# Feed-forwards as one stream of seven-product blocks, with the down projection in it and the operand scaled once

## Chip, cores and metric

One Trainium2 chip, one core, float32 data. The metric is the device time of one execution in microseconds (us); times of a kernel are medians over several runs.

## What is computed

One step of a two-layer decoder for 512 prompt tokens and 8 tokens of running sequences, 520 columns in all, with 1024 features. Each layer is half a feed-forward, a mixer (latent attention in layer 0, a gated short convolution in layer 1) and half a feed-forward, so there are four feed-forwards:

```
def rmsnorm(x, g):
    xf = x.astype(jnp.float32)
    inv = lax.rsqrt(jnp.mean(xf * xf, axis=-1, keepdims=True) + EPS)
    return (xf * inv).astype(x.dtype) * g
def swiglu(h, wg, wu, wd):
    return (jax.nn.silu(h @ wg) * (h @ wu)) @ wd
...
        xp = xp + 0.5 * swiglu(rmsnorm(xp, norm_ffn1[i]), w_ffn1_gate[i], w_ffn1_up[i], w_ffn1_down[i])
```

wg and wu are 1024 x 2816, wd is 2816 x 1024. The mixers are outside the change.

## The kernel before, in words

**Numbers.** Every product is made of three matmuls: each float32 operand is split into a rounded part (hi, on ACT, `split_hi` L388 or `first_hi` L560 and its kin) and the rest (lo, on DVE, `split_lo` L397, `first_lo` L566), and hi*hi + hi*lo + lo*hi is added up in PSUM. A matmul has 128 x 128 weights and 260 columns, half of the 520; a PSUM bank takes one such half.

**A feed-forward** is two chunks of 11 tiles of 128 hidden features. The first tile of a chunk uses the unit buffers and is plain; of the others `KINDS` says C (plain) or S (seven products), in the order CCSSCSSCSS and SCSSCSSCSS. A plain tile (`plain_tile`) multiplies gate and up weights with all of h: 2 x 8 x 3 x 2 = 96 matmuls. In a seven-product tile (`block_tile` L810) the product of (gate, up) weights in two halves of the 1024 features with the tokens in two halves is made of seven half products (`half_product` L727) of 4 x 3 = 12 matmuls, 84 in all. It needs sums of weights, which GpSimd (POOL) makes (`weight_sums` L618, four adds of 128 x 512 per tile, L629 to L638), their splits (m4, m5, m63, m7; L588, L597, L606, L616), and sums of the operand, made once per feed-forward on DVE and ACT (`mix_diff` L645 to `mix_rest`) from x without its row factor inv. Each product has a bank; ACT copies one of them (`keep_m1` L888), and DVE adds them up (L1026 to L1050).

inv is multiplied in afterwards, on the gate (L997, L1041) and on the output (L1164). The hidden tile silu(gate) * up (L1007, L1013) is split into g_hi (ACT, L886) and g_lo (DVE, L1017). After its 11 tiles the down projection of the chunk runs plainly: 8 output tiles x 11 x 3 x 2 = 528 matmuls (`product` L407), scaled and added to x on DVE (L1164, L1167). In the second chunk each finished tile of x is published for the next stage: h_hi on ACT (L426), h_lo on DVE (L437), its square on ACT (L433), added to acc on DVE (L446).

**Order.** Each engine has its own instruction list, written out by hand: `plain_then_block`, `block_then_block`, `block_then_plain` and `block_then_down` interleave on ACT and DVE what a tile and the next one need. Split weights lie in a ring of six half tiles (`RING`), raw weights in four slots loaded by SyncE. Nothing is reordered at run time: an engine that waits holds up all that stands behind it.

**The opening of a feed-forward**: TensorE does the first unit, the matmul of the squares' sums, the second unit and two plain tiles; meanwhile DVE takes the reciprocal (L470), ACT the root (L475, which writes inv), and the operand's sums are made.

## Time and profile before

| | |
|---|---|
| median of 3 runs | 2437.41 us (2435.6 to 2437.86) |
| profiled execution, span | 2426.2 us (its own time isn't given; the median less the span is 11.2 us) |
| TensorE busy | 2371.8 us, 98% |
| DVE busy | 1543.2 us, 64% |
| ACT busy | 987.8 us, 41% |
| POOL busy | 344.5 us, 14% |
| HBM traffic | 194.27 MB read, 2.87 MB written |

PE is TensorE's matmuls, PEld its weight loads. A share is of the whole span, over stages with different limits; windows and timelines tell of single stretches. "A <- B" in a list of waits says that A sat idle until B was done.

### The profile page before, as it was taken

What the parts mean: (1) busy time and instruction counts of PE and PEld (TensorE: products, weight loads), DVE (VectorE), ACT (ScalarE), POOL (GpSimd) and SP (SyncE); (2) the same over time, 40 slices, a digit from 0 to 9 for tenths busy, and PEclk for the clock granted to TensorE, in tenths of its full rate; (3) what the DMA queues carried; (4) which work ended last, traced back from release to release, by engine and by line L of the source; (5) the groups of instructions that cost most, each with busy time, mean ns of one, the idle gap of its engine ahead of it and who ended that gap; (6) DMA issues with size and microseconds to landing.
All of it is one profiled execution on the core that took longest, in us unless ns stands there. A gap on an engine that the chain in (4) does not pass through costs nothing.

```text
span 2426.2 us, 47136 instructions
## 1 busy us (share of the span) xinstructions
PE 2371.8 (98%) x18561; PEld 2307.0 (95%) x18561; DVE 1543.2 (64%) x2361; ACT 987.8 (41%) x1926; POOL 344.5 (14%) x226
## 2 busy tenths in 40 slices
PE   7999999999999999999999999999999999999998
PEld 7999999875999999989999999999999999999998
DVE  7855865555555555547865767864765666874773
ACT  5422433464455555534432434432433224432431
POOL 1412410000000000000312410312310000331320
PEclk9999999999999999999999999999999999999999
DMA  4324324210211111203323323323333332323332
GB/s 125 104 82 118 88 85 126 90 37 26 62 34 50 47 46 44 62 10 87 97 89 111 94 84 102 96 83 109 98 88 104 88 90 87 94 85 115 89 88 79
DMA packets 373257, 199.76 MB, mean 82 GB/s; under 512 B 31680, under 2 KB 369686, under 8 KB 373064
## 3 DMA queue, kind: packets, MB, share of 16 engines
q1 hardware_dynamic: 372884, 197.03, 28.1%
q8 instruction: 126, 2.06, 0.4%
q14 instruction: 67, 0.55, 0.1%
q10 hardware_dynamic: 180, 0.11, 0.0%
HBM read 194.27 MB, written 2.87 MB: 81 GB/s over the span
## 4 chain that ended last, share of the span: by engine, by line
PE 89%; DVE 6%; issue 2%; ACT 2%; DMA 0%; SPq 0%; ACTq 0%; DVEq 0%; POOL 0%; POOLq 0%
PE ps L1960 16%; PE ps L412 15%; PE ps L416 14%; PE ps L414 14%; PE ps L733 7%; PE ps L734 7%; PE ps L735 7%; PE ps L1886 1%; PE ps L1749 1%; PE ps L1774 1%; PE ps L1898 1%; ACT sq L2244 1%; PE ps L1889 1%; PE ps L1773 1%; DVE mix_lo L680 0%
## 5 line engine op out<-in xcount | busy, mean ns | idle before, releaser
L401 DVE TENSOR_TENSOR w_lo<-raw,w_hi 128x512 fp32r<-128x512 f32 (+2 forms) x200 | 202.9, 1014 | 346.1 <-ACT w_hi L395 341.0
L395 ACT CAST w_hi<-raw 128x512 fp32r<-128x512 f32 (+2 forms) x200 | 174.0, 870 | 466.7 <-PE ps L416 413.1
L412 PE MATMUL ps<-g_hi,w_hi 128*128 128x260 f32 x1408 | 284.5, 284 | 0.3
L416 PE MATMUL ps<-g_hi,w_lo 128*128 128x260 f32 x1408 | 283.7, 283 | 0.0
L414 PE MATMUL ps<-g_lo,w_hi 128*128 128x260 f32 x1408 | 283.4, 283 | 0.0
L629 POOL TENSOR_TENSOR wsum<-raw 128x512 f32<-128x512 f32 x52 | 73.4, 1411 | 1206.2 <-DMA raw<-in_w_ffn_up 869.3
L412 PE MATMUL ps<-h_hi,w_hi 128*128 128x260 f32 x1168 | 236.9, 284 | 5.1 <-DVE h_lo L2596 2.2
L416 PE MATMUL ps<-h_hi,w_lo 128*128 128x260 f32 x1168 | 235.5, 283 | 0.0
L414 PE MATMUL ps<-h_lo,w_hi 128*128 128x260 f32 x1168 | 235.4, 283 | 0.0
L2007 ACT ACTIVATE ksq<-ps 128x384 f32<-128x384 f32 (+1 forms) x384 | 146.8, 456 | 196.6 <-PE ps L1960 196.6
L412 PEld LDWEIGHTS ps<-g_hi,w_hi 128*128 128x128 f32 x1408 | 216.9, 188 | 1.1 <-issue 1.1
L414 PEld LDWEIGHTS ps<-g_lo,w_hi 128*128 128x128 f32 x1408 | 217.5, 188 | 0.0
L416 PEld LDWEIGHTS ps<-g_hi,w_lo 128*128 128x128 f32 x1408 | 217.2, 188 | 0.0
L412 PEld LDWEIGHTS ps<-h_hi,w_hi 128*128 128x128 f32 x1168 | 180.4, 189 | 6.3 <-DVE h_lo L2596 2.4
L416 PEld LDWEIGHTS ps<-h_hi,w_lo 128*128 128x128 f32 x1168 | 180.7, 189 | 0.0
L414 PEld LDWEIGHTS ps<-h_lo,w_hi 128*128 128x128 f32 x1168 | 180.5, 189 | 0.0
L1960 PE MATMUL ps<-wuk_hi,latT_hi 128*128 128x384 f32 (+2 forms) x768 | 173.7, 334 | 6.3 <-DVE latT_lo L2078 2.9
L1960 PE MATMUL ps<-wuk_lo,latT_hi 128*128 128x384 f32 (+1 forms) x768 | 173.5, 334 | 0.0
L1960 PE MATMUL ps<-wuk_hi,latT_lo 128*128 128x384 f32 (+1 forms) x768 | 162.2, 319 | 0.0
L882 ACT ACTIVATE silu_t<-gate_t 128x520 f32<-128x520 f32 x88 | 56.4, 641 | 254.5 <-DVE gate_t L1041 164.9
L2086 DVE TENSOR_REDUCE kss<-ksq 128x8 f32<-128x1024 f32 x128 | 154.7, 1209 | 0.0
L733 PE MATMUL ps<-mix_hi,w_hi 128*128 128x260 f32 x520 | 148.3, 285 | 0.8 <-DVE w_lo L606 0.8
(416 smaller groups left out, 5989.1 us busy)
## 6 DMA issues: line engine op xcount, KB each, us to landing
raw<-in_w_ffn_gate SPq DMA_DIRECT2D x88, 512.0 KB, 3.9
raw<-in_w_ffn_up SPq DMA_DIRECT2D x88, 512.0 KB, 4.4
raw<-in_w_ffn_down SPq DMA_DIRECT2D x64, 448.0 KB, 3.8
raw<-in_w_ffn_down SPq DMA_DIRECT2D x64, 256.0 KB, 2.7
cache<-in_cache_latent SPq DMA_DIRECT2D x128, 128.0 KB, 2.0
raw<-in_w_conv_in SPq DMA_DIRECT2D x24, 512.0 KB, 3.8
raw<-in_w_o_attn SPq DMA_DIRECT2D x8, 512.0 KB, 4.2
cache<-in_cache_krope SPq DMA_DIRECT2D x128, 32.0 KB, 1.8
```

Source lines behind the costliest of these rows:

```text
L395: nc.scalar.copy(w_hi[:, un.half, 0:n] if dst is None else dst, src).then_inc(unit_hi_made, 1)
L401: nc.vector.tensor_tensor(w_lo[:, un.half, 0:n], src, w_hi[:, un.half, 0:n], ALU.subtract).then_inc(unit_lo_made, 1)
L412: nc.tensor.matmul(o[b], hi, mh[:, x0 + b * HALF:x0 + (b + 1) * HALF], start=start, stop=False)
L414: nc.tensor.matmul(o[b], hi, ml[:, x0 + b * HALF:x0 + (b + 1) * HALF], start=False, stop=False)
L416: mm = nc.tensor.matmul(o[b], lo, mh[:, x0 + b * HALF:x0 + (b + 1) * HALF], start=False, stop=stop)
L629: nc.gpsimd.tensor_tensor(wsum5[:, 0, :], u1, u2, ALU.add).then_inc(sums_made, 1)
L733: nc.tensor.matmul(o, hi[:, kc], mh(k), start=k == 0, stop=False)
L734: nc.tensor.matmul(o, hi[:, kc], ml(k), start=False, stop=False)
L735: mm = nc.tensor.matmul(o, lo[:, kc], mh(k), start=False, stop=k == KH - 1)
L1960: mm = nc.tensor.matmul(ps[:, o + e, 0:nn], x, wd[:, c, c0:c0 + nn], start=(c == 0 and q == 0), stop=(c == KC - 1 and q == 2))
L2007: ins = nc.scalar.activation(ksq[:, t % 2, c0:c0 + nn], ps[:, o + e, 0:nn], ACT.Square)
L2086: nc.vector.tensor_reduce(kss[:, s, t, :], ksq[:, t % 2, :].rearrange("p (h d) -> p h d", h=H), AX.X, ALU.add).then_inc(kss_made, 1)
```

## The change

A feed-forward becomes one stream of 34 blocks (`ORDER`): a unit (T), two plain tiles (C), 19 gated seven-product blocks (S) and 12 output blocks (D), in three groups of 8, 8 and 6 hidden tiles. Two hidden tiles, an even and an odd one, make a pair, the operand of the down projection; its set (7 x 260 columns: three as they are, M0 to M3 mixed) is made by `pair_mix` on DVE, rounded by `pair_hi` on ACT and completed by `pair_lo` on DVE. The four output blocks of a group each make two output tiles by seven products, over 4 pairs (3 in the last group), and stand one gated block into the next group; the last four stand at the end.

Per block four products, in the order M12's first, M63's first, M75's first and M4, go one after the other into one bank (A), and ACT copies the running sum after each of the first three (`keep_first`, `keep_second`, `keep_third`); TensorE waits for the copy before it goes on in that bank. A block has four banks, and two blocks take turns.

The operand is multiplied with gain and inv once, on DVE (`scaled_dve`), mixed on POOL (`mix_pool`), rounded on ACT (`set_hi`) and completed on DVE (`set_lo`). Gates of seven-product blocks are no longer scaled. POOL makes weight sums for the 31 seven-product blocks, four each, and also adds 12 first halves to x (`first_add`, 520 columns), 8 of 260 (`second_add`) and six squares to acc. DVE adds the rest (`tile_out`) and, in the last group, publishes two tiles per block. The loads of the down projection become loads of blocks; the bytes are the same.

The diff, cut to its core:

```diff
-CHUNK = NF // 2
-DOWN = (4, CHUNK - 4)
-PAIRS = CHUNK // 2
-ADDS = 6
+PAIRS = (4, 4, 3)
+BASES = (0, 8, 16)
+BLOCKS = 34
+LOADS = 2 * (BLOCKS - 1)
+PARTS = 260
+ADDS = 4
+EA, EB, OA, OB, M0, M2, M1, M3 = range(8)
+MIX = 8 * HALF
+SET = 7 * HALF
...
+        ORDER = ([("T", 0, 0), ("C", 0, 1), ("C", 0, 2)] + [("S", 0, y) for y in range(3, 8)] + [("S", 1, 0)]
+                 + [("D", 0, y) for y in range(4)] + [("S", 1, y) for y in range(1, 8)] + [("S", 2, 0)]
+                 + [("D", 1, y) for y in range(4)] + [("S", 2, y) for y in range(1, 6)] + [("D", 2, y) for y in range(4)])
+        SIZE = {"T": 0, "C": 6, "S": 8, "D": 8}
+        GATE, UP = 0, 2
+        M12, M63, M75, M4 = 0, 2, 4, 6
+        RING = 6
...
+                pool.wait_ge(part_lo_made, ahead.end(M75, 2))
+            nc.gpsimd.tensor_tensor(s5, u1, u2, ALU.add).then_inc(sums_made, 1)
+            pool.wait_ge(sums_made, 4 * bk.s + 1)
+            nc.gpsimd.tensor_tensor(s6, s5, g1, ALU.add).then_inc(sums_made, 1)
+            pool.wait_ge(sums_made, 4 * bk.s + 2)
+            nc.gpsimd.tensor_tensor(s3, s6, g2, ALU.add).then_inc(sums_made, 1)
+            nc.gpsimd.tensor_tensor(s7, u2, s6, ALU.subtract).then_inc(sums_made, 1)
...
+            for o, y in ((EA, k), (OA, k + KH)):
+                g = KD * GAIN[bk.stage] + y
+                ins = nc.vector.scalar_tensor_tensor(out=f[:, o * HALF:(o + 2) * HALF], in0=xT[:, y * T:(y + 1) * T],
+                                                     scalar=gain[:, g:g + 1], in1=inv[:], op0=ALU.mult, op1=ALU.mult)
+            ins.then_inc(scaled_made, 1)
...
+            pool.wait_ge(scaled_made, KH * at + k + 1)
+            first_mix(nc.gpsimd.tensor_tensor, f).then_inc(mix_made, 1)
+            pool.wait_ge(mix_made, done + 1)
+            nc.gpsimd.tensor_tensor(part(M1), part(M0), part(OA), ALU.subtract).then_inc(mix_made, 1)
+            pool.wait_ge(mix_made, done + 2)
+            nc.gpsimd.tensor_tensor(part(M3), part(M1), part(OB), ALU.add).then_inc(mix_made, 1)
...
+            nc.scalar.copy(hs[:, k, 0], scaled(at)[:, k % 2, HALF:]).then_inc(set_hi_made, 1)
+        def set_lo(dve, at, k):
+            dve.wait_ge(set_hi_made, own_sets(at, k + 1))
+            nc.vector.tensor_tensor(hs[:, k, 1], scaled(at)[:, k % 2, HALF:], hs[:, k, 0], ALU.subtract).then_inc(set_made, 1)
...
+            dve.wait_ge(hid_made, bk.t + 1)
+            pairs_read(dve, bk)
+            first_mix(nc.vector.tensor_tensor, mixes[:]).then_inc(pair_mixed, 1)
+            dve.wait_ge(pair_mixed, 3 * bk.pair + 1)
+            nc.vector.tensor_tensor(piece(M1), piece(M0), piece(OA), ALU.subtract).then_inc(pair_mixed, 1)
+            dve.wait_ge(pair_mixed, 3 * bk.pair + 2)
+            nc.vector.tensor_tensor(piece(M3), piece(M1), piece(OB), ALU.add).then_inc(pair_mixed, 1)
...
+            mix_pool(pool, at, 0)
+            mix_pool(pool, at, 1)
+            weight_sums(pool, blocks[at][3])
+            mix_pool(pool, at, 2)
+            mix_pool(pool, at, 3)
...
+                nc.gpsimd.tensor_tensor(xT[:, x0:x0 + T], xT[:, x0:x0 + T], gate_t[:], ALU.add).then_inc(first_added, 1)
...
+            for bk in blocks[at][3:]:
+                if bk.b + 1 < BLOCKS:
+                    weight_sums(pool, blocks[at][bk.b + 1])
+                elif more:
+                    for k in range(2, 6):
+                        square_add(pool, nc.gpsimd.tensor_tensor, n + 1, k)
+                if bk.out:
+                    first_add(bk)
+                    if bk.c < 2:
+                        second_add(bk)
+                    elif more and bk.d in (1, 2):
+                        square_add(pool, nc.gpsimd.tensor_tensor, n + 1, bk.d - 1)
...
+                half_product(bk, M12, A, EB, not late, True, rest).then_inc(part_used, 1)
+                half_product(bk, M12 + 1, B, OB, not late, True, rest).then_inc(part_used, 1)
+                pe.wait_ge(part_lo_made, bk.end(M63, 2))
+                pe.wait_ge(kept, 3 * bk.s + 1)
+                if bk.last_pair:
+                    half_product(bk, M63, A, M1, False, False, late)
+                    pe.wait_ge(set_made, pair_sets(at, PAIRS_ALL * (at + 1)))
+                half_product(bk, M63, A, M1, False, True, rest).then_inc(part_used, 1)
+                half_product(bk, M63 + 1, C, OA, not late, True, rest).then_inc(part_used, 1)
+                pe.wait_ge(part_lo_made, bk.end(M75, 2))
+                pe.wait_ge(kept, 3 * bk.s + 2)
+                half_product(bk, M75, A, M2, False, True).then_inc(part_used, 1)
+                half_product(bk, M75 + 1, E, M0, True, True).then_inc(part_used, 1)
+                pe.wait_ge(part_lo_made, bk.done)
+                pe.wait_ge(kept, 3 * bk.s + 3)
+                half_product(bk, M4, A, M3, False, True).then_inc(part_used, 2)
...
+                nc.scalar.copy(bk.first(), ps[:, bk.bank, 0:HALF]).then_inc(kept, 1)
...
+                m75_hi(act, bk)
+                if bk.last_pair:
+                    pair_hi(act, old, MIX_PART)
+                keep_first(bk)
+                m4_hi(act, bk)
+                if old.kind == "S" and old.odd and not bk.last_pair:
+                    pair_hi(act, old)
+                if shown:
+                    publish_hi(act, n + 1, k)
+                keep_second(bk)
+                if shown:
+                    square_act(act, n + 1, k)
+                if nxt:
+                    first_hi(act, nxt)
                 else:
+                    next_unit(0)
+                keep_third(bk)
+                if shown:
+                    publish_hi(act, n + 1, k + 1)
+                if nxt:
+                    m63_hi(act, nxt)
                 else:
+                    next_unit(1)
+                if bk.gated:
+                    silu(bk)
+                if shown:
+                    square_act(act, n + 1, k + 1)
...
+                after(old)
+                if pair:
+                    pair_mix(dve, old)
+                if bk.last_pair:
+                    pair_lo(dve, old, RAW_PART)
+                    pair_lo(dve, old, MIX_PART)
+                m75_lo(dve, bk)
+                second_made(bk)
+                m4_lo(dve, bk)
+                if pair and not bk.last_pair:
+                    pair_lo(dve, old)
+                if shown:
+                    publish_lo(dve, n + 1, k)
+                first_begun(bk)
+                if nxt:
+                    first_lo(dve, nxt)
+                elif Unit(u0 + 2).n < LAST_UNIT:
+                    split_lo(dve, Unit(u0 + 2))
+                first_made(bk)
+                up_made(bk)
+                if nxt:
+                    m63_lo(dve, nxt)
+                elif Unit(u0 + 3).n < LAST_UNIT:
+                    split_lo(dve, Unit(u0 + 3))
+                if shown:
+                    publish_lo(dve, n + 1, k + 1)
...
+            scale_gate(own[0])
+            scaled_dve(dve, at, 0)
+            plain_hid(own[0])
+            scaled_dve(dve, at, 1)
+            scale_gate(own[1])
+            first_lo(dve, own[2])
+            set_lo(dve, at, 0)
+            scaled_dve(dve, at, 2)
+            set_lo(dve, at, 1)
+            scaled_dve(dve, at, 3)
+            up_lo(dve, own[2])
+            set_lo(dve, at, 2)
+            plain_hid(own[1])
+            first_lo(dve, own[3])
+            pair_mix(dve, own[1])
+            set_lo(dve, at, 3)
+            scale_gate(own[2])
+            pair_lo(dve, own[1])
+            m63_lo(dve, own[3])
```

Not shown are the splits m63, m75 and m4 of each block (1024, 1024 and 512 columns in wide blocks, 768, 768 and 384 in the last group's output blocks), of the kind of the old ones, `hid` (two DVE operations of 260 columns), and on DVE the four adds of 260 columns of each block, each with one operand in PSUM (`second_made`, `first_begun`, `first_made`, `up_made`).

## Rows read from the trace of the kernel before

**Rows 1.** The page: span, and each engine's busy us, share and instructions.

```profile
span 2426.2 us, 47136 instructions
...
PE 2371.8 (98%) x18561; PEld 2307.0 (95%) x18561; DVE 1543.2 (64%) x2361; ACT 987.8 (41%) x1926; POOL 344.5 (14%) x226
```

**Rows 2.** Windows: us, then busy us of PE, PEld, DVE, ACT, POOL; clock; DMA.

```profile
1131.63:1497.83 366.20, 364.48 (x3020) 363.00 (x3019) 256.31 (x330) 140.16 (x204) 85.20 (x52) 1.00 0.33 95
1715.00:1751.00 36.00, 36.00 (x302) 35.92 (x301) 29.43 (x41) 14.37 (x23) 16.50 (x10) 1.00 0.32 91
```

**Rows 3.** Waits of TensorE from 1484 to 1860: us, times, longest.

```profile
PE ps L733 <- DVE w_lo L606: 0.8, 1, 0.8
PE ps L412 <- DVE x_lo L578: 0.5, 1, 0.5
PE ps L412 <- DVE h_lo L437: 0.4, 1, 0.4
```

**Rows 4.** Timeline of TensorE: start, length, line, operands.

```profile
1699.78 0.40 PE L412 MATMUL ps<-h_hi,w_hi 128*128 128x260 f32 x2
...
1706.98 0.28 PE L733 MATMUL ps<-h_hi,x_hi 128*128 128x260 f32 x1
...
1709.87 0.28 PE L733 MATMUL ps<-mix_hi,w_hi 128*128 128x260 f32 x1
```

**Rows 5.** Timeline of DVE, same columns, in a window of seven-product tiles.

```profile
1174.52 1.22 DVE L606 TENSOR_TENSOR w_lo<-wsum,w_hi 128x1024 fp32r<-128x1024 f32 x1
...
1176.59 0.69 DVE L1017 TENSOR_TENSOR g_lo<-hid_t,g_hi 128x520 fp32r<-128x520 f32 x1
1177.64 2.30 DVE L568 TENSOR_TENSOR w_lo<-raw,w_hi 128x1024 fp32r<-128x1024 f32 x1 [0.36 <-ACT w_hi L564]
...
1180.31 0.42 DVE L1034 TENSOR_TENSOR gate_t<-up_t,ps 128x260 f32<-128x260 f32 x1
...
1181.52 2.03 DVE L578 TENSOR_TENSOR w_lo<-raw,w_hi 128x1024 fp32r<-128x1024 f32 x1
1183.47 1.78 DVE L1041 TENSOR_TENSOR gate_t<-gate_t,inv 128x520 f32<-128x520 f32 x1
...
1186.00 0.70 DVE L1007 TENSOR_TENSOR hid_t<-up_t,silu_t 128x520 f32<-128x520 f32 x1
```

**Rows 6.** Timeline of POOL in the same window: the four sums of a tile.

```profile
1177.57 1.29 POOL L629 TENSOR_TENSOR wsum<-raw 128x512 f32<-128x512 f32 x1 [6.51 <-DMA raw<-in_w_ffn_up]
1178.93 2.16 POOL L633 TENSOR_TENSOR wsum<-wsum,raw 128x512 f32<-128x512 f32 x1
1181.17 1.30 POOL L635 TENSOR_TENSOR wsum<-wsum,raw 128x512 f32<-128x512 f32 x1
1182.42 2.27 POOL L638 TENSOR_TENSOR wsum<-raw 128x512 f32<-128x512 f32 x1
```

**Rows 7.** Groups by form: line, operation, count, busy us, mean ns, idle before.

```profile
L629 POOL TENSOR_TENSOR wsum<-raw 128x512 f32<-128x512 f32 x52 | 73.4, 1411 | 1206.2 <-DMA raw<-in_w_ffn_up 869.3 <-DVE w_lo L597 219.8 <-DVE x_lo L597 117.1
...
L588 DVE TENSOR_TENSOR w_lo<-raw,w_hi 128x512 fp32r<-128x512 f32 x36 | 24.5, 681 | 1.5 <-ACT w_hi L584 1.5
...
L891 ACT COPY up_t<-ps 128x260 f32<-128x260 f32 x52 | 19.0, 366 | 0.0
...
L437 DVE SCALAR_TENSOR_TENSOR h_lo<-xT,gain,h_hi 128x520 fp32r<-128x520 f32 x24 | 18.2, 760 | 20.6 <-ACT h_hi L426 20.6
```

**Rows 8.** Timeline around the opening of the third feed-forward: ACT, then TensorE.

```profile
1501.27 0.64 ACT L475 ACTIVATE inv<-sq 128x520 f32<-128x520 f32 x1 [0.92 <-DVE sq L470]
1501.82 1.04 ACT L564 CAST w_hi<-raw 128x1024 fp32r<-128x1024 f32 x1
...
1525.22 0.28 PE L733 MATMUL ps<-h_hi,w_hi 128*128 128x260 f32 x1
```

**Rows 9.** The page's DMA issues: size, and median us to landing.

```profile
raw<-in_w_ffn_up SPq DMA_DIRECT2D x88, 512.0 KB, 4.4
```

1161 lines of the change are left out of this document (531 added, 630 removed).

## The prediction

> **What bounds the kernel now.** I read the page first: the matrix engine is busy 98% of the span, the vector engine (DVE) 64%, GpSimd (POOL) 14% [rows 1]. Then the windows: in the 366.2 us between the reciprocals of two neighbouring feed-forwards TensorE works 364.48 us at a granted clock of 1.00, the higher of its two levels [rows 2]. The waits say the same: in one feed-forward TensorE waits three times, 1.7 us together [rows 3]. So a feed-forward is worth its matmuls. Their pitch is in the timeline: 60 matmuls of whole tiles in 7.20 us and the 24 of two half products in 2.89 us, 0.1204 us each in both forms [rows 4]. (The 0.28 us of a row is its length; rows overlap.) The 3012 matmuls that the code issues per feed-forward give 362.6 us, which leaves 3.6 us.
>
> **Removed.** Before: 9 plain tiles of 96 matmuls, 13 seven-product tiles of 84, and a down projection of 2 x 8 x 11 x 6 = 1056, 3012 in all. After: 3 plain tiles (288), 19 gated blocks of 84 (1596), 8 output blocks of 84 and 4 of 63 (924), 2808 in all. The 204 that go are worth 24.6 us per feed-forward, 98.2 us in four. Nothing else that goes is on TensorE's path: the multiplication by inv (L1041), the rounding of the hidden tile and its rest (L886, L1017) and the three adds of L1034 to L1050 lie beside the matmuls.
>
> **What it costs: the port that two engines share.** In a window of paired seven-product tiles, the same subtraction of 1024 columns takes 1.22 us at 1174.52 and 2.30 us at 1177.64, just after a POOL sum has begun at 1177.57 [rows 5, 6]. The next sum, issued at 1178.93 while that subtraction runs, takes 2.16 us and not 1.29. So an operation that reads two SBUF tiles waits until the other engine's is through, both ways. An add with a PSUM operand (L1034, 0.42 us at 1180.31) runs under that same sum and isn't held up. From the rows: a POOL sum of 512 columns holds the port for 1.15 us (2.30 - 1.22, plus the 0.07 by which it was ahead), a DVE operation for its row less 0.14 us (1.08 for 1024 columns). The Trainium skill (SBUF — State Buffer, Who interferes with whom) states this as an exclusive lock held for the whole instruction; what the whole rows as holds would give is the last rival.
>
> Now I count the port's demand per feed-forward after the change. DVE's holds: 0.28 us for 260 columns, 0.55 for 520, 0.54 for 512, 1.08 for 1024 [rows 5, 7]; by the slope between 512 and 1024, 0.81 for 768 and 1.92 for the 1820 columns of a pair's set. POOL is only seen at 512 columns; an add of 260 lies between half of that and the whole, and I take the proportion (hold 0.6, row 0.75 with its wait), since DVE's rows follow it. A gated block needs three splits of 1024, one of 512 and the first half of hid: 4.06, times 19 = 77. The 11 pairs need 0.55 + 0.28 + 0.28 + 1.92 = 3.0 each, 33. Output blocks: 8 x 3.8 and 4 x 3.1 = 43. The opening (plain splits, eight scalings, four sets) 18, publishing and the rest 8. Together 179 us. POOL's: four sums per block, 4.6 for 27 blocks and 3.5 for the 4 narrow ones, 138; adds into x 12 x 1.17 + 8 x 0.6 = 19; six squares 7; the mixing of the operand 9. Together 173 us, against 60 now (52 sums in four feed-forwards [rows 7]: 13 x 4 x 1.15). The sum is **352 us for a feed-forward whose matmuls would take 338**. No engine alone is over the line: DVE's own work is about 264 us (256.31 now, collisions included [rows 2]) and POOL's about 200.
>
> **A pair of gated blocks, step by step.** TensorE needs 168 x 0.1204 = 20.2 us. The buffers of the four sums are free once m75_lo has read them, and m75_hi needs the fourth sum, so the order closes into a loop. From the end of m75_lo of the odd block: sum 1.2, m4_lo 0.55, sum 1.2, first_lo 1.1, sum 1.2, m63_hi on ACT 1.05 (the fourth sum beneath it), m63_lo 1.15, hid 0.75, pair_mix 1.55, m75_lo 1.1: 10.85. Then with the set of the pair: sum 1.2, m4_lo 0.55, sum 1.2, pair_lo 1.95, sum 1.2, first_lo 1.1, sum 1.2, m63_lo 1.15, hid 0.75, m75_lo 1.1: 11.4. The loop is 22.3 us, 2.0 over TensorE. It reaches TensorE in two places: keep_third waits on ACT for pair_lo, with m63_hi, silu and the next m75_hi behind it, and the last product (M4) waits for keep_third since it adds to the bank that is copied; and first_lo of the next block comes late. With three runs of gated blocks, the first pair of each at half price: 3 x 1.0 + 6 x 2.0 = **15 us**. The bounds: 0 if TensorE hides it, 20 if every one of ten pairs pays 2.0.
>
> **Opening.** Inv is ready at 1501.91 and the first seven-product tile begins at 1525.22 [rows 8], 23.3 us later; with the wait at k = 3 there are 24.4. POOL's order is mix, mix, four sums, mix, mix. It starts 2.0 us after inv (gate scaling, two scalings): 4 x 2.85 + 5.3 = 16.7 us, then set_hi (ACT, 1.7 for 1820 columns, as its 1.04 for 1024 [rows 8]) and set_lo 1.95 of the last set. That is 22.4 without a collision. DVE's port work before it is 11.6 us; at two thirds met, 7.7 us, the set is 5.7 late: **6 us**, between 0 and 12.
>
> **Output blocks.** The eight wide ones have port demand of 3.8 + 6.4 = 10.2 us against 10.1 of matmuls; first_add stands behind the sums of the next block, and keep_first waits for it: 0.4 each, **3 us** (0 to 8). The four narrow ones have 7.6 us of matmuls and about 10.2 of port (publish_lo on DVE, first_add and a square on POOL): 2.6 each, of which work done ahead hides some, **8 us** (4 to 12); in the last feed-forward nothing is published, 2 there. **Handover:** x of tiles 6 and 7 is complete after fifth square, first_add and tile_out, then h_hi and h_lo, one operation of 520 columns each: some 6 us after the last matmul, of which the 36 matmuls of k = 0 to 5 cover 4.3: **2 us**, none in the last. DMA moves the same bytes, and a slot is free about 5 us before its next use against landings of 4.4 us [rows 9] of a unit: nothing. The chained bank itself costs a copy of 0.37 us [rows 7] under a half product of 1.44 us: nothing while ACT is free. The other stages keep their orders: nothing.
>
> **Sum.** 15 + 6 + 3 + 8 + 2 = 34 us against 24.6 gained: +9.4 in each of three, and 26 - 24.6 = +1.4 in the last; 29.6 us in all. The profiled execution has a span of 2426.2 us, which becomes 2455.8; the median of the runs is 11.2 us above it (2437.41), which I carry along: **2467 us**.
>
> **Rivals.** *The forecast*, the port and the loops on it come out ahead of the matmuls, between 2440 and 2500: chance 0.54.
> *The port packs well* (the other side: faster). Place: the same loop, the two engines filling each other's gaps nearly without loss. Then a feed-forward takes the port's 352 us plus some 8 of the opening in which nobody can use it, 360 against 366.2: 2437 - 25 = 2412. It decides once collisions and dependent gaps add under 2% to the demand (366/360). For it: POOL can run under DVE's PSUM adds, some 84 us of them. Against: in the busy stretch 1176.59 to 1186.60 holds fill 4 x 1.15 and 3.8 of DVE's, 8.4 of 10.0 us [rows 5, 6]. Chance 0.21.
> *TensorE stays the bound.* If my holds are too long by a tenth, only the opening and the handover pay: 2437 - 98 + 4 x 8 = 2371, at best 2345. For it: only 1.7 us of waits now, though DVE is 29.43 of 36 us busy beside 16.50 of POOL [rows 2, 3]. Against: those tiles come two and then a plain one, in which POOL rests. Chance 0.10.
> *The waits add up.* ACT's fixed order (keep_second behind pair_hi of 1.7 us, kept waits in each block) stalls TensorE besides the port; at 45 us per feed-forward, 2437 + 4 x 20.4 = 2519. Chance 0.12.
> *Whole rows as holds.* With 1.29 and 1.22 us in place of 1.15 and 1.08 the demand is 194 + 202 = 396, plus 8; 404 - 366.2 in four is +151, 2588 us. Rows 5 and 6 speak against it: the waiting engine is let in 0.14 us before the other's row ends. Chance 0.03. It is the skill's rule read literally.
>
> **How the numbers follow.** The prediction is the likeliest case. The range 2385 to 2515 takes in the forecast, the well packed port and half of the adding waits; it leaves out the TensorE bound, the literal lock and the far end. The forecast's own range is 2440 to 2500. A measurement of this kernel can tell 0.2%, some 5 us, from no change. Faster by more: 0.21 + 0.10 = 0.31. Within it: 0.05, the low edge of the forecast. Slower: 0.64.
>
> **What would show it.** Right: 2808 matmuls per feed-forward, at 0.12 us; TensorE's busy share down to some 90% and waits of it for ACT (gate_t, mixes) and DVE (w_lo, x_lo, hs) of 25 to 35 us per feed-forward; POOL's sums averaging over 1.7 us and DVE's splits over 1.6; pairs of gated blocks 22 us apart, the narrow output blocks about 10 each; a gap before the first block of about 6 us. Wrong: gated blocks at 10.1 us without waits of TensorE, or a granted clock other than 1.00.

## The result, and the profile after

The changed kernel takes 2544.58 us (median of 4 runs) against 2436.51 us before (4 runs): a ratio of 1.044, 95% interval 1.042 to 1.046. It is slower by 108 us where 29.6 were forecast, and outside the range.

The page of the changed kernel, the lines that answer to [rows 1], and then windows between the reciprocals of neighbouring stages (columns as in [rows 2]): the second feed-forward, and the third up to the convolution's:

```profile
span 2543.5 us, 47588 instructions
...
PE 2337.7 (92%) x17745; PEld 2234.6 (88%) x17745; DVE 1947.0 (77%) x2594; ACT 1235.5 (49%) x2234; POOL 1101.3 (43%) x660
```

```profile
1170.87:1564.09 393.22, 352.76 (x2814) 342.70 (x2813) 356.47 (x387) 202.28 (x281) 277.34 (x162) 0.99 0.31 89
1564.09:1964.40 400.31, 356.54 (x2833) 346.51 (x2832) 357.40 (x390) 200.95 (x279) 277.14 (x162) 0.98 0.31 88
```

The matmuls did fall: 2814 rows, where [rows 2] has 3020. But the stretch is 393.22 us, not 366.20. DVE is busy 356 us of it and POOL 277, where the holds had promised about 264 and 200; most of the difference is time in which an operation's row is open and it waits for the other engine: in memset_sums below, where POOL reads nothing for its sums, DVE is busy 286 us of a period. So 70 of the 92 us are such waiting, and DVE's own work was put up to 20 us too low. TensorE's waits in the third feed-forward (us, times, longest), against three before [rows 3]:

```profile
PE ps L932 <- ACT mixes L1012: 19.1, 10, 5.8
PE ps L532 <- DVE w_lo L661: 6.5, 1, 6.5
PE ps L932 <- ACT gate_t L995: 5.3, 12, 1.0
PE ps L932 <- ACT gate_t L999: 4.1, 11, 0.9
PE ps L932 <- DVE w_lo L671: 2.5, 2, 1.7
PE ps L932 <- DVE hs L788: 1.7, 1, 1.7
PE ps L932 <- DVE hs L747: 1.5, 1, 1.5
```

**Where the span's 117.3 us come from** (the same instruction in both traces, e.g. the reciprocals at 1131.63, 1497.83, 1865.42, 2056.10 before and 1170.87, 1564.09, 1964.40, 2154.40 after): first feed-forward 31.5, attention 7.7, second 27.0 (393.2 - 366.2), third 32.7, convolution -0.7, last 19.0. The first matmul of attention, at 395.8 and 427.3, parts the first two. The 117.3 are 9 more than the 108 between the medians because the profiled execution of the kernel before was a short one: wherever it ran again, its span lies 1.8 or 1.9 us under its own time, not the 11.2 of the table before, so that execution took some 2428 us against a median of 2436.51.

**Inside a feed-forward**, `keep_first`, ACT's first copy in each block, is a clock. In the timeline of ACT it starts at 1639.48, 1652.45 and 1662.12:

```profile
1639.48 0.38 ACT L995 COPY gate_t<-ps 128x260 f32<-128x260 f32 x1
...
1648.15 0.38 ACT L1012 COPY mixes<-ps 128x260 f32<-128x260 f32 x1 [3.24 <-DVE pairs L788]
...
1652.45 0.36 ACT L995 COPY gate_t<-ps 128x260 f32<-128x260 f32 x1
```

A block in which the pair just finished is mixed and split (I call it a pair's block) takes 13.0 us, the next one 9.7: 22.6 for two, where their matmuls need 20.2. This repeats in every feed-forward to 0.1 us. Wide output blocks take 10.6 (11.0 the first). What fills a pair's block is in the timelines of DVE and POOL:

```profile
1641.78 1.22 DVE L681 TENSOR_TENSOR w_lo<-wsum,w_hi 128x1024 fp32r<-128x1024 f32 x1
1642.91 0.42 DVE L1117 TENSOR_TENSOR gate_t<-gate_t,ps 128x260 f32<-128x260 f32 x1
1643.25 1.75 DVE L692 SCALAR_TENSOR_TENSOR x_lo<-raw,x_hi 128x512 fp32r<-128x512 f32 x1
1644.92 3.14 DVE L788 TENSOR_TENSOR pairs<-mixes,pairs 128x1820 fp32r<-128x1820 f32 x1
...
1648.32 1.96 DVE L651 TENSOR_TENSOR w_lo<-raw,w_hi 128x1024 fp32r<-128x1024 f32 x1
```

```profile
1643.17 1.28 POOL L705 TENSOR_TENSOR wsum<-raw 128x512 f32<-128x512 f32 x1 [4.73 <-DVE w_lo L681]
1644.52 1.63 POOL L707 TENSOR_TENSOR wsum<-wsum,raw 128x512 f32<-128x512 f32 x1
1646.23 2.96 POOL L709 TENSOR_TENSOR wsum<-wsum,raw 128x512 f32<-128x512 f32 x1
1649.15 2.26 POOL L710 TENSOR_TENSOR wsum<-raw,wsum 128x512 f32<-128x512 f32 x1
```

m4_lo (L692) has 0.68 us to do (L588 of [rows 7]) and takes 1.75 because a sum began 0.08 us ahead of it; pair_lo (L788) takes 3.14 for 2.05; keep_third (L1012) stands 3.24 us on ACT for it, and TensorE 1.5 us for keep_third. POOL itself is idle for 4.73 us before, held by m75_lo (L681).

### The profile page after: what moved, and what is told of

Its sections match the earlier page's. It is cut to its first block, busy times and chain, and to the rows that moved or that the text cites. A ratio compares the mean times of both kernels' runs of the same rounds, so it can differ in the third digit from the quotient of the medians.

```text
span 2543.5 us, 47588 instructions
## 1 busy us (share of the span) xinstructions
PE 2337.7 (92%) x17745; PEld 2234.6 (88%) x17745; DVE 1947.0 (77%) x2594; ACT 1235.5 (49%) x2234; POOL 1101.3 (43%) x660
## 4 chain that ended last, share of the span: by engine, by line
PE 44%; POOL 19%; DVE 15%; issue 13%; ACT 7%; DMA 0%; DVEq 0%; SPq 0%; POOLq 0%; ACTq 0%
PE ps L2023 15%; PE ps L932 4%; POOL xT L827 4%; PE ps L532 4%; DVE pairs L788 4%; PE ps L536 4%; PE ps L534 4%; POOL wsum L710 3%; POOL wsum L705 3%; PE ps L934 3%; PE ps L933 3%; POOL wsum L709 3%; POOL wsum L707 3%; ACT pairs L782 2%; DVE mixes L728 1%
## 5 line engine op out<-in xcount | busy, mean ns | idle before, releaser
L932 PE MATMUL ps<-hs,w_hi 128*128 128x260 f32 x1512 | 434.7, 287 | 59.5 <-ACT mixes L1012 41.2
L933 PE MATMUL ps<-hs,w_hi 128*128 128x260 f32 x1512 | 427.3, 283 | 0.0
L934 PE MATMUL ps<-hs,w_lo 128*128 128x260 f32 x1512 | 427.2, 283 | 0.0
L932 PEld LDWEIGHTS ps<-hs,w_hi 128*128 128x128 f32 x1512 | 284.3, 188 | 75.7 <-issue 61.8
L933 PEld LDWEIGHTS ps<-hs,w_hi 128*128 128x128 f32 x1512 | 285.4, 189 | 0.0
L934 PEld LDWEIGHTS ps<-hs,w_lo 128*128 128x128 f32 x1512 | 284.8, 188 | 0.0
L710 POOL TENSOR_TENSOR wsum<-raw,wsum 128x512 f32<-128x512 f32 (+1 forms) x124 | 269.7, 2175 | 0.0
L932 PE MATMUL ps<-hs,x_hi 128*128 128x260 f32 x728 | 208.7, 287 | 29.4 <-ACT mixes L1012 11.7
L709 POOL TENSOR_TENSOR wsum<-wsum,raw 128x512 f32<-128x512 f32 (+1 forms) x124 | 225.7, 1820 | 9.7
L932 PE MATMUL ps<-pairs,w_hi 128*128 128x260 f32 x720 | 207.3, 288 | 20.1 <-ACT gate_t L995 9.2
L933 PE MATMUL ps<-hs,x_hi 128*128 128x260 f32 x728 | 205.7, 283 | 0.0
L934 PE MATMUL ps<-hs,x_lo 128*128 128x260 f32 x728 | 205.5, 282 | 0.0
L933 PE MATMUL ps<-pairs,w_hi 128*128 128x260 f32 x720 | 203.7, 283 | 0.0
L934 PE MATMUL ps<-pairs,w_lo 128*128 128x260 f32 x720 | 203.3, 282 | 0.0
L651 DVE TENSOR_TENSOR w_lo<-raw,w_hi 128x1024 fp32r<-128x1024 f32 (+1 forms) x80 | 167.5, 2093 | 39.3 <-ACT w_hi L647 39.3
L707 POOL TENSOR_TENSOR wsum<-wsum,raw 128x512 f32<-128x512 f32 (+1 forms) x124 | 184.7, 1490 | 9.7
```

What stands on the lines that cost most here:

```text
L651: nc.vector.tensor_tensor(ring(LO, bk, M12, 2), bk.raw_row(0), ring(HI, bk, M12, 2), ALU.subtract).then_inc(part_lo_made, 2)
L707: nc.gpsimd.tensor_tensor(s6, s5, g1, ALU.add).then_inc(sums_made, 1)
L709: nc.gpsimd.tensor_tensor(s3, s6, g2, ALU.add).then_inc(sums_made, 1)
L710: nc.gpsimd.tensor_tensor(s7, u2, s6, ALU.subtract).then_inc(sums_made, 1)
L932: nc.tensor.matmul(o, hi[:, kc], mh[:, xc], start=start and k == 0, stop=False, skip_group_check=goes_on)
L933: nc.tensor.matmul(o, hi[:, kc], ml[:, xc], start=False, stop=False, skip_group_check=goes_on)
```

## The experiments

Each is an edit of the changed kernel. "Period" is the time from the second feed-forward's reciprocal to the third's (393.2 in the changed kernel, 338.1 of it matmuls), "two blocks" the time from keep_first to keep_first over a pair's block and its neighbour (22.6). short_sums, memset_sums, copy_sums and three_sums leave sums of the weights out, short_adds leaves out most columns of DVE's adds of a PSUM bank; they compute something else and only measure time. Every kernel of the table ran once, and the kernel before took 2423.55 to 2439.28 us beside them, so the period is the sharper reading; attention, whose code is unchanged, also varies by up to 10 us from kernel to kernel (735.8 to 745.4).

| run | period | two blocks | time |
|---|---|---|---|
| short_sums | 357.3 | 20.3 | 2399.1 |
| memset_sums | 357.5 | 20.3 | 2404.1 |
| copy_sums | 374.5 | 21.4 | 2461.8 |
| three_sums | 384.2 | 22.2 | 2503.3 |
| five_sums | 421.2 | 24.5 | 2653.9 |
| short_adds | 396.8 | 22.8 | 2554.6 |
| up_lo_early | 393.3 | 22.6 | 2544.0 |
| opening_both | 393.1 | 22.6 | 2544.8 |
| keep_third_free | 393.3 | 22.6 | 2545.3 |
| free_and_opening | 392.9 | 22.6 | 2544.2 |
| pair_lo_first | 393.3 | 22.6 | 2543.3 |
| two_buffers | 409.4 | 24.4 | 2597.2 |
| two_buffers_late | 387.0 | 22.0 | 2508.4 |
| pairs_later | 384.4 | 21.6 | 2511.9 |
| pairs_and_opening | 385.3 | 21.6 | 2513.7 |
| conv_weights_first | 393.1 | 22.6 | 2539.9 |

### Is it the port?

**short_sums.**

```diff
+            u1, u2, g1, g2, s5, s6, s3, s7 = [z[:, 0:8] for z in (u1, u2, g1, g2, s5, s6, s3, s7)]
```

> The changed kernel, but each of the four weight sums of a block on POOL is made for 8 of its 512 (384) columns; waits and order stay, and the rest of the summed tiles holds zeros (this leaves the sums out). Port theory (POOL's sums and DVE's operations hold one port in turn, and the loop of sums runs through it): a feed-forward falls from 393 us to its 338 us of matmuls plus what is left of opening and handover, 5 to 10 us, so 343 to 350 between two reciprocals, and the whole to some 2340 to 2380 us; m4_lo's row falls from 1.75 to 0.70 us and pair_lo's from 3.14 to 2.05. Waits without a port (ACT's order, pair_lo ahead of keep_third): every even block still pays its 2.8 us, a feed-forward stays over 370 and the whole over 2450.

**memset_sums.**

```diff
-            nc.gpsimd.tensor_tensor(s5, u1, u2, ALU.add).then_inc(sums_made, 1)
+            nc.gpsimd.memset(wsum75[:, 0:2 * w], 0.0).then_inc(sums_made, 1)
...
```

> The changed kernel, but each weight sum on POOL is a memset of 1024 columns: about as long (some 1.1 us by the slope of the rows of 64 and 128 columns), it reads nothing (this leaves the sums out). If it is the two operands read from SBUF on both engines that exclude each other, DVE's rows come to their lone values (0.70 for m4_lo, 1.2 for the splits, 2.05 for pair_lo), POOL's rows are all alike, and the time comes to within 10 us of the kernel with short sums, 2340 to 2390 us. If any POOL operation on SBUF holds the port, or if it is the plain length of the four sums in the loop that counts, it stays at 2480 to 2550 us.

**copy_sums.**

```diff
-            nc.gpsimd.tensor_tensor(s5, u1, u2, ALU.add).then_inc(sums_made, 1)
+            nc.gpsimd.tensor_copy(wsum75[:, 0:2 * w], bk.raw_row(1)).then_inc(sums_made, 1)
...
```

> The changed kernel, but each weight sum on POOL is a copy of 1024 columns from the raw weights (this leaves the sums out): one tile read from SBUF where the sum reads two and the memset none. If a single operand read holds the port like two do, m4_lo and pair_lo are stretched again (1.4 to 1.75 and about 3 us) and the time is 2480 to 2600 us, by the length of the copy; if only two operands do, DVE's rows stay at their lone values and the time at 2400 to 2410 as with the memsets. I expect the first.

Groups of POOL by form in memset_sums, then in copy_sums (count, busy us, mean ns):

```profile
L705 POOL MEMSET wsum<- 128x1024 f32 x108 | 103.2, 956 | 503.9 <-DVE w_lo L681 360.6 <-DVE x_lo L681 143.3
```

```profile
L710 POOL COPY wsum<-raw 128x1024 f32<-128x1024 f32 x108 | 203.9, 1888 | 0.0
L709 POOL COPY wsum<-raw 128x1024 f32<-128x1024 f32 x108 | 179.0, 1657 | 6.7
```

And DVE and POOL in a pair's block of memset_sums:

```profile
1561.59 0.69 DVE L692 SCALAR_TENSOR_TENSOR x_lo<-raw,x_hi 128x512 fp32r<-128x512 f32 x1
1562.19 2.05 DVE L788 TENSOR_TENSOR pairs<-mixes,pairs 128x1820 fp32r<-128x1820 f32 x1
...
1564.49 1.22 DVE L651 TENSOR_TENSOR w_lo<-raw,w_hi 128x1024 fp32r<-128x1024 f32 x1
```

```profile
1561.48 0.95 POOL L705 MEMSET wsum<- 128x1024 f32 x1 [7.53 <-DVE w_lo L681]
1562.49 0.96 POOL L707 MEMSET wsum<- 128x1024 f32 x1
1563.51 0.95 POOL L709 MEMSET wsum<- 128x1024 f32 x1
1564.40 0.96 POOL L710 MEMSET wsum<- 128x1024 f32 x1
```

Four memsets run right under m4_lo and pair_lo, and none of the six is stretched. A copy, undisturbed 1.04 us (0.09 longer than the memset) and reading one tile, brings the stretching back: m4_lo 1.48, pair_lo 2.88, its own rows 1.9 and 1.7 on the mean. So it is POOL's reading of SBUF beside a DVE operation with two SBUF operands, not its writing and, with a copy only 0.09 us longer than the memset, hardly its length; with the memsets two blocks go from 22.6 to TensorE's own 20.3 us, the period from 393.2 to 357.5. The Trainium skill (SBUF — State Buffer, Who interferes with whom) says just this: a DVE instruction with two SBUF inputs contends with a GpSimd instruction that reads SBUF, not with one that only writes it. These runs agree (2461.8 against 2404.1 us; periods 374.5 against 357.5). The copy's time is below the 2480 to 2600 us that were expected, its rows are as expected.

The expected period of 343 to 350 us (and 2340 to 2380 or 2390 in all) was missed, though: 357.5 - 338.1 = 19.4 us of a period stay without any sum on the port. TensorE's waits over that period of memset_sums:

```profile
PE ps L532 <- DVE w_lo L661: 3.0, 1, 3.0
PE ps L932 <- DVE w_lo L681: 2.8, 1, 2.8
PE ps L932 <- DVE hs L747: 2.2, 1, 2.2
PE ps L932 <- DVE hs L788: 1.7, 1, 1.7
PE ps L932 <- DVE w_lo L671: 1.6, 1, 1.6
...
```

The starts of its matmuls place them: gaps of 7.3 us in the opening, 2.7 where the last pair's set is made right ahead of its use (hs L788 among them), some 6 in the narrow blocks and the handover.

### Demand, or its order?

**three_sums** and **five_sums** change the demand, **short_adds** the time in which the port is free of DVE.

```diff
-            nc.gpsimd.tensor_tensor(s7, u2, s6, ALU.subtract).then_inc(sums_made, 1)
+            nc.gpsimd.tensor_tensor(s7[:, 0:8], u2[:, 0:8], s6[:, 0:8], ALU.subtract).then_inc(sums_made, 1)
```

> The changed kernel with the fourth sum (s7) made for 8 columns only (this leaves it out): one sum less per block. With five sums a gated pair took 24.5 us, with four 22.6, with none that reads SBUF 20.25, which is TensorE's own pace. Port theory: 0.83 us of a pair for each microsecond of sums, so 2.3 us less demand give 20.7 us a pair; wide output blocks from 10.6 to 10.15; a feed-forward falls by 17 to 25 us, 2450 to 2480 us in all. If it is the length of the chain sums, m63_hi, m63_lo, m75_hi, m75_lo that counts, then only what stands behind the fourth sum moves (m75_hi): the even block falls by at most 1 us, 2510 to 2530 us.

```diff
             if ahead:
+                pool.wait_ge(part_lo_made, ahead.end(M63, 2))
...
+            nc.gpsimd.tensor_tensor(s3, u1, u2, ALU.add).then_inc(sums_made, 1)
...
+            if ahead:
                 pool.wait_ge(part_lo_made, ahead.end(M75, 2))
+            nc.gpsimd.tensor_tensor(s7, u2, s6, ALU.subtract).then_inc(sums_made, 1)
             nc.gpsimd.tensor_tensor(s5, u1, u2, ALU.add).then_inc(sums_made, 1)
...
```

> The changed kernel with one more sum per block (u1 + u2 is made twice): the first three sums need only the buffer of m6 and m3, so they begin after m63_lo of the block before instead of after m75_lo; POOL's idle time of 3.1 and 4.7 us ahead of the sums goes. Port alone sets the pace (each microsecond of demand counts): 27 more sums of 1.15 us per feed-forward are 31 us more demand, so slower by 10 to 30 us per feed-forward, 2590 to 2660 us. The loop sets the pace (the sums of the next block wait for m75_lo of this one, and port waits only stretch the loop): the loop is cut, gated pairs go from 22.6 to 20.5 to 21.5 us, 10 to 20 us less per feed-forward, 2470 to 2510 us. Neither (pair_lo ahead of keep_third): 2535 to 2550.

```diff
-                nc.vector.tensor_tensor(gate_t[:, HALF:], gate_t[:, HALF:], bank(bk, 1), ALU.add).then_inc(added, 1)
+                nc.vector.tensor_tensor(gate_t[:, HALF:HALF + 8], gate_t[:, HALF:HALF + 8], bank(bk, 1)[:, 0:8], ALU.add).then_inc(added, 1)
...
```

> The changed kernel with DVE's four adds and subtractions of a PSUM bank per block cut to 8 of 260 columns (this leaves them out), 0.41 to some 0.1 us each: 2.4 to 2.8 us of DVE's time per gated pair that needs no port. If a pair's 22.6 us are DVE's own order, filled with its work and its waits for the port (it idles 0.8 us of a pair), a pair falls to TensorE's 20.2 and a feed-forward by some 25 us: 2440 to 2465 us. If the port's demand alone is the limit (20.3 us a pair by the holds, plus losses), these adds are where POOL has the port undisturbed, and taking them away gives nothing: 2525 to 2545 us.

One sum less frees the wide output blocks (10.6 to 10.1 us, as expected) but a pair's block only falls from 13.0 to 12.2: 22.2 and not 20.7 us. The second theory had that block (0.8 us, at most 1), neither had the time, 2503.3 us. My reading, not tested by itself: what counts most is the three sums that run while m4_lo, pair_lo and first_lo are due, and a fourth behind them costs a pair less. One sum more, begun earlier, cost 28.0 us a period. This run changes two things at once: two_buffers below starts its sums about as early without adding one and costs 16.2, and TensorE's clock fell too (below). Taking 2.4 us of DVE's own time per pair away gave nothing (396.8, even 3.6 us more, and 2554.6 us, above both expected ranges). DVE then idles more for ACT's rounding of the third sum (L667, 153.3 us in 80 waits for the gate weights alone); that POOL also lost the stretches in which DVE didn't want the port is argued. So the plain load of DVE is excluded as the bound, though DVE looked full.

**keep_third_free** and **pair_lo_first** test the wait that the trace names as the largest.

```diff
-                    act.wait_ge(set_made, pair_sets(at, bk.pair))
+                    if bk.odd:
+                        act.wait_ge(set_made, pair_sets(at, bk.pair))
+                    else:
+                        act.wait_ge(pair_mixed, 3 * bk.pair - 2)
```

> The changed kernel with one wait weakened: keep_third of an even gated block, which writes the piece EA of the mixes, waits for the pair's first mix (the last reader of EA) and no longer for pair_lo. It is what TensorE waits 1.6 us for in every even block (58.8 us in 37 waits). Chain theory: that wait is the cost, so it goes, even blocks come from 12.9 to some 11.3 us, 9 times 1.6 = 14 us per feed-forward less, some 2485 to 2495 us. Port theory: POOL and DVE have as much to do on the port as before and the order on DVE is the same, so the wait only moves to the next one in the loop (gate_t, first_lo, m63_lo): a gain of 0 to 5 us per feed-forward, 2525 to 2545 us.

```diff
-                m4_lo(dve, bk)
                 if pair and not bk.last_pair:
                     pair_lo(dve, old)
+                m4_lo(dve, bk)
```

> The changed kernel with two neighbours on DVE exchanged: pair_lo stands ahead of m4_lo. Port demand is the same. If pair_lo's lateness ahead of keep_third is what even blocks pay for, it ends about 1.3 us earlier (it needs pair_hi, 0.4 us later than m4_lo begins now) and even blocks fall by 1.0 to 1.3, some 10 us per feed-forward, 2500 to 2510 us. If the loop over the port is the cost, the pair stays at 22.6 us and the time at 2535 to 2550.

Both gave 393.3. In keep_third_free TensorE's waits for the mixes (58.8 us in 37 over the whole changed kernel) have left the head of the list, and these stand there:

```profile
PE ps L932 <- DVE w_lo L651: 35.7, 23, 1.7
PE ps L932 <- DVE x_lo L651: 30.0, 19, 1.8
```

first_lo stands behind pair_lo on DVE. In pair_lo_first the wait of 1.6 us splits into 1.1 and 0.7, for m4_lo (L692) and first_lo (L651). The wait that the list showed as the largest was only the last of several with nearly the same end.

**two_buffers** and **two_buffers_late** keep the demand and move the sums. A second buffer for two of the four sums takes turns with the first, and both runs also have the weak wait of keep_third_free, which alone gave nothing; the second run adds the last two lines.

```diff
+                wsum75b = sb("wsum75b", [P, 2 * W], F32, r)
...
-                pool.wait_ge(part_lo_made, ahead.end(M75, 2))
+                if ahead.at != bk.at:
+                    pool.wait_ge(part_lo_made, ahead.end(M75, 2))
+                else:
+                    pool.wait_ge(part_lo_made, ahead.end(M63, 2))
...
+                if bk.b > 4 and blocks[bk.at][bk.b - 2].kind == "S" and blocks[bk.at][bk.b - 2].odd:
+                    pool.wait_ge(pair_mixed, 3 * blocks[bk.at][bk.b - 2].pair + 3)
```

> The changed kernel with a second buffer for the sums s7 and s5 (in 4 KB that lie unused behind the pairs), used by turns, and the weak wait of keep_third that alone gave nothing. The four sums of the next block now begin after m63_lo instead of after m75_lo; nothing is added to the port's demand. If the loop (sums wait for m75_lo, m63_hi waits for the third sum, the next m75_lo for both) sets the pair's 22.6 us: 20.3 to 21.3 us a pair, a feed-forward 12 to 20 us shorter, 2465 to 2500 us. If what counts is how often a DVE operation on the path meets a sum (five sums, which also began early, stretched the three small mixes from 0.43 to 1.29 us each and gave 24.5 us a pair): the mixes are met again, and the pair stays at 22 to 23.5 us, 2535 to 2580.

> As the run before, but the sums of the block after a finished pair begin only behind the pair's three mixes on DVE (before m75_lo still). Loop theory: a little worse than with the earliest start, 2475 to 2505. Meeting theory: the mixes are spared, only m75_lo of those blocks can meet a sum, and the even-numbered ahead blocks gain their 1.9 us: 21.0 to 22.0 us a pair, 5 to 14 us per feed-forward less, 2490 to 2525 us, and better than the earliest start.

Begun as early as possible, the sums made the kernel slower by 16.2 us a period; behind the mixes, faster by 6.2. The timeline of DVE in two_buffers, then in two_buffers_late: the three mixes and m75_lo after them.

```profile
1662.15 1.34 DVE L742 TENSOR_TENSOR mixes<-mixes 128x520 f32<-128x520 f32 x1
1663.53 1.40 DVE L786 TENSOR_TENSOR mixes<-mixes 128x260 f32<-128x260 f32 x1
1664.97 1.41 DVE L788 TENSOR_TENSOR mixes<-mixes 128x260 f32<-128x260 f32 x1
1666.30 2.28 DVE L684 TENSOR_TENSOR w_lo<-wsum75b,w_hi 128x1024 fp32r<-128x1024 f32 x1
```

```profile
1617.96 0.70 DVE L744 TENSOR_TENSOR mixes<-mixes 128x520 f32<-128x520 f32 x1
1618.70 0.43 DVE L788 TENSOR_TENSOR mixes<-mixes 128x260 f32<-128x260 f32 x1
1619.16 0.43 DVE L790 TENSOR_TENSOR mixes<-mixes 128x260 f32<-128x260 f32 x1
1619.51 1.22 DVE L684 TENSOR_TENSOR w_lo<-wsum75b,w_hi 128x1024 fp32r<-128x1024 f32 x1
```

With four sums waiting in a row, each of these DVE operations waits for a sum, the first for 0.6 us and the others for 1.0, whether they have 0.43 or 1.22 us to do. The four rows above are 6.43 us long in the one and 2.78 in the other. So the loop through the one buffer was there, but cutting it doesn't pay while the sums meet the short operations on the path.

The 16.2 us aren't all waits, though. TensorE's granted clock over the period is 0.95 in two_buffers, where the changed kernel has 0.99:

```profile
1175.62:1585.01 409.39, 361.33 (x2814) 355.59 (x2813) 361.17 (x387) 201.22 (x281) 254.44 (x162) 0.95 0.30 86
1668.60:1672.00 3.40, 3.36 (x15) 3.37 (x16) 3.40 (x5) 1.15 (x2) 0.00 (x0) 0.50 0.35 98
```

In a pair TensorE now waits once, 2.7 us for m75_lo, where it waited 1.6 for keep_third and 0.5 for a smaller wait, and after most such gaps a stretch of 3.4 us follows at 0.50, the lower level (the second line). By the starts of the matmuls the gaps over the period grew by some 7 us, and some 170 matmuls stand in stretches at the lower level against some 23, each 0.09 us late: 13 us. In five_sums (clock 0.96) there are some 140 of them, 10 of its 28 us. So the meetings are the first cause and the clock, which fell with the longer gaps, is the larger part of the price. In two_buffers_late it is 0.98. The time of two_buffers, 2597.2 us, is above what either theory expected.

**pairs_later** is two_buffers_late with pair_hi and pair_lo moved behind the next block's first_hi and first_lo (on DVE; they are taken out of their old places).

```diff
                 elif Unit(u0 + 2).n < LAST_UNIT:
                     split_lo(dve, Unit(u0 + 2))
+                if pair and not bk.last_pair:
+                    pair_lo(dve, old)
                 first_made(bk)
```

> As two_buffers_late, with the pair's split moved back in both orders: pair_hi on ACT behind first_hi of the next block, pair_lo on DVE behind first_lo of the next block. In two_buffers_late TensorE waits 1.6 us in every even block for that first_lo, which stands behind pair_lo (3.1 us, having met sums). If pair_lo's place ahead of first_lo is now the cost: even blocks 12.2 to some 10.7 us, 20.4 to 20.7 us a pair, 11 to 14 us per feed-forward less, 2450 to 2470 us. If the port's demand is the limit (the wait only moves on, to m63_lo): 2495 to 2510.

2.6 us a period less than two_buffers_late instead of 11 to 14; two blocks 21.6. The wait of 1.6 us for first_lo became 0.5 and 0.9 for other operations. What is left wasn't taken apart further; that it is the port's plain demand is argued.

### The opening

**up_lo_early**, **opening_both**, and their sum with the weak wait, **free_and_opening**:

```diff
             scaled_dve(dve, at, 2)
+            up_lo(dve, own[2])
             set_lo(dve, at, 1)
             scaled_dve(dve, at, 3)
-            up_lo(dve, own[2])
```

```diff
-            weight_sums(pool, blocks[at][3])
             mix_pool(pool, at, 2)
             mix_pool(pool, at, 3)
+            weight_sums(pool, blocks[at][3])
```

> The changed kernel with one operation of the opening moved: up_lo of the third tile stands on DVE ahead of set_lo(1) and scaled_dve(3) instead of behind them. Theory that the 6.8 us wait in the middle of the third tile is this order and no more: the wait goes (up_lo is done at some 1586 instead of 1592), and with it the lower granted clock after it; but the sets of k = 2 and 3 come no earlier, rather 1.2 us later, so a part comes back as a wait at k = 2 or 3 of the first seven-product block: a gain of 2 to 5 us per feed-forward, 2525 to 2537 us in all. If the sets are ready by then: 8 us each, 2513. If the opening is bound by the sets: nothing, 2540 to 2550.

> The changed kernel with two moves in the opening: up_lo of the third tile earlier on DVE (that alone turned a wait of 6.5 us for w_lo into one of 7.1 us for x_lo, 7 us later), and on POOL the four sums of the first seven-product block behind the mixing of the third and fourth operand instead of ahead of it. ACT's set_hi(2) waited 11.4 us for that mixing, with first_hi of the first block behind it. If the place of the sums is the cause: set_hi(2) some 5 us earlier, the first seven-product block 5 to 8 us earlier, 20 to 32 us in all (also the lower clock after the 6.7 us gap goes), 2510 to 2525 us. If the sums are then late themselves (m63_hi of the first block): a gain of 2 to 4 us each, 2528 to 2536.

> Both edits, the weakened wait of keep_third and the two moves of the opening. They touch different stretches, so their gains should add: by the port theory some 2500 to 2520 us, by the chain theory 2455 to 2475 us.

Nothing in any of the three. The first keep_first comes 40.9 us after the reciprocal in the changed kernel, 41.0, 40.7 and 40.7 in these. The 6.7 us gap of TensorE moves from the middle of the third tile to the first block's first_lo (7.1), then in part to set_lo(3) (6.1 for `hs L747`, with 3.5 left for first_lo). In opening_both the sums stand where DVE makes the mixes of the first pair, and these take 1.79, 1.37 and 1.37, where the same operations take 0.70, 0.43 and 0.43 undisturbed. In memset_sums, with no sum on the port, it is 36.4.

**pairs_and_opening** adds to pairs_later both moves, set_lo(3) ahead of those mixes, and on ACT the rounding of the third sum (m63_hi) ahead of pair_hi:

```diff
-            pair_mix(dve, own[1])
             set_lo(dve, at, 3)
             scale_gate(own[2])
+            pair_mix(dve, own[1])
+            m63_lo(dve, own[3])
             pair_lo(dve, own[1])
-            m63_lo(dve, own[3])
```

> As pairs_later, with the opening reordered as well: up_lo of the third tile early, the sums of the first block behind the mixing, and set_lo(3) ahead of the mixes of the first pair on DVE (they met sums and took 4.5 us for 1.5 with set_lo(3) behind them), m63_hi ahead of pair_hi on ACT. If the order of the opening is its cost: the first seven-product block some 3 to 5 us earlier, 12 to 20 us less than pairs_later. If the port is full in the opening: 0 to 4 us less, as both earlier reorders of the opening.

0.9 us a period more than pairs_later. The first keep_first comes at 41.8: now m63_hi waits 5.3 us on ACT for the third sum.

### The handover into the convolution

The third feed-forward cost 5.7 us more than the second. SyncE's queue in the changed kernel, and ACT behind it:

```profile
1915.69 5.56 SPq L808 DMA_DIRECT2D raw<-in_w_ffn_down  x2
1943.24 0.35 SPq L1300 DMA_DIRECT2D st_nat<-in_state_conv  x1
...
1944.60 8.39 SPq L506 DMA_DIRECT2D raw<-in_w_conv_in  x6
```

```profile
1948.45 1.04 ACT L515 CAST w_hi<-raw 128x1024 fp32r<-128x1024 f32 x1 [6.86 <-issue]
1949.40 0.37 ACT L1012 COPY mixes<-ps 128x260 f32<-128x260 f32 x1
```

The state's tile st_nat now lies over the pairs, so its load waits for the last m4_lo of the feed-forward; the convolution's weights stand behind it on the queue, ACT's split of them ahead of keep_third, and TensorE waits 5.8 us for keep_third (the longest wait of the list above). **conv_weights_first**:

```diff
         def conv_sp(sp, u0):
+            for j in range(2):
+                c0 = j % 3 * KD * P
+                load_unit(sp, Unit(u0 + j), conv_u[:, :, c0:c0 + P], UC, KD)
             sp.wait_ge(part_lo_made, blocks[FFNS_BEFORE(CONV_NORM) - 1][-1].done)
```

> The changed kernel with one reorder on SP's queue: the first two weight units of the convolution are issued ahead of the load of its state, which waits for the last m4_lo of the feed-forward before it (st_nat now lies over the pairs). In the trace SP stands 22 us at that wait, the first unit lands at 1948.4, ACT's split of it stands ahead of keep_third, and TensorE waits 6.0 us. If that is the handover's cost: the step from the third feed-forward's reciprocal to the convolution's falls from 400.3 to 394 to 395.5 us, and the time by some 5 us, 2538 to 2541; the other feed-forwards stay at 393.2. If the port work of the last blocks is behind it anyway (POOL's squares and adds): 399 to 400.3, nothing.

The step fell from 400.3 to 395.1 us and the other periods stayed (393.1, 190.0): shown. Part of it is the clock, which in the changed kernel stands at 0.50 from 1948.3 to 1955.1, behind that wait, and in this run stays at 1.00 there.

### Does a cured order win?

> The kernel of two_buffers_late once more, timed against the kernel before: 2505 to 2512 us, a ratio of 1.030 +- 0.003 where the changed kernel has 1.044: the cure of the meetings gives back a third of the loss and doesn't beat the kernel before.

> The kernel of pairs_later timed. Its feed-forward was 2.6 us shorter than that of two_buffers_late (384.4 against 387.0), while its whole was 3.5 us longer, all of it ahead of the second feed-forward, where nothing differs. If that part is only scatter, it comes out 5 to 11 us below two_buffers_late_timed, 2497 to 2505; if the order of the first feed-forward does it, 0 to 5 us above.

two_buffers_late: 2514.21 us, ratio 1.033 (1.031 to 1.035); pairs_later: 2503.27, ratio 1.028 (1.025 to 1.031). Of the 108 us lost, 41 come back with the same arithmetic, and with the convolution's weights first some 5 more would (not run together). Neither beats the kernel before. The first came 2 us above the range it was expected in. The second came 10.9 us below the first, which is what I had expected if the 8 us that pairs_later loses ahead of the second feed-forward are scatter.

The profiles say where these 8 us lie. From the first matmul of attention to the second feed-forward's reciprocal the code is the same, and it takes 735.8 and 736.7 us in the two profiles of two_buffers_late, 745.4 and 743.7 in those of pairs_later. All of it is in the first part, up to the matmuls on `latT`, and goes with the granted clock: 203.0 and 204.7 us at 0.99 and 0.98, against 213.5 twice at 0.94. The changed kernel shows the same against the one before, 211.9 us at 0.94 for 204.7 at 0.98, with a stretch at the lower level that lasts 20.5 us for 6.8:

```profile
512.40:519.20 6.80, 6.80 (x34) 6.80 (x34) 2.28 (x7) 3.32 (x8) 0.00 (x0) 0.50 0.00 0
555.60:576.10 20.50, 20.50 (x53) 11.44 (x53) 9.01 (x32) 5.77 (x18) 0.00 (x0) 0.50 0.20 57
```

(The first line is of the kernel before.) Why the clock stays low for longer in one kernel than in another stays open. It need not be a property of the kernel: the four runs of pairs_later fall into 2499.3 and 2499.4 us at a mean clock of 0.982 and 2507.2 and 2512.5 at 0.978.

## Why the prediction was wrong

**The mechanism held.** 2808 matmuls per feed-forward at the same pitch; the named waits of TensorE (gate_t, mixes, w_lo, x_lo, hs), though some 38 us of them in the second feed-forward and 44 in the third, where 25 to 35 were forecast; sums of POOL over 1.7 us on the mean and first_lo (L651) at 2.1 (the other splits 1.4 to 1.6, where over 1.6 was forecast); two gated blocks in 22.6 us, 22.3 forecast from the loop. That match is partly luck: with the loop cut and the sums behind the mixes two blocks still took 22.0. One of the signs of being wrong also came, if slightly: the clock of a period is 0.99 and 0.98, not 1.00. The exclusion between two-operand reads, on which the whole sum stood, was shown by the memset. The rival "TensorE stays the bound" (2371) fell, as did "the port packs well" (2412): two blocks in 21.6 us is the best order that was found.

**The step that failed is the sum 15 + 6 + 3 + 8 + 2 = 34**, each place priced once for the port alone or for an order alone. In the second feed-forward 55.1 us stand over the matmuls: 19.4 of them stay without any of POOL's reads, and the reads add 35.7. By place:

| term | forecast | measured |
|---|---|---|
| gated blocks | 15 | 23.3 |
| wide output blocks | 3 | 4.8 |
| narrow output blocks, with the step into them | 8 | 8.7 |
| opening, up to the first keep_first | 6 | about 10.5 |
| handover | 2 | the rest, about 8 |

- *Gated blocks, "3 x 1.0 + 6 x 2.0".* Two blocks cost 2.4 and not 2.0, and the first pair of a run costs as much as the others: the intervals of keep_first (11.9 12.9 9.7 12.9 9.7 13.0 in the first run of six blocks, of 10.1 each) sum to 9.4 over. My half price for the first pairs had no row behind it. The upper bound given there, 20, was too low as well.
- *Opening, "the set is 5.7 late".* I followed one chain, to the set of k = 3, and priced collisions at two thirds of DVE's port work. TensorE in fact loses 6.7 us in the middle of the third tile, waiting for up_lo (L661), which is behind set_lo(1) and scaled_dve(3) on DVE; the set of k = 3, the term I priced, costs 1.5, and m63_lo (L671) behind it another 1.7, which counts in the first gated block. After the first gap it runs slower for a while. Windows of 4 us right behind it and after that (the value before the last two is the granted clock):

```profile
1592.40:1596.40 4.00, 3.99 (x18) 4.00 (x19) 1.77 (x1) 2.66 (x2) 3.84 (x4) 0.50 0.44 131
1596.40:1600.40 4.00, 4.00 (x34) 4.00 (x33) 3.93 (x6) 1.72 (x1) 1.05 (x1) 0.96 0.00 0
```

  18 matmuls in the one and 34 in the other: 0.50 is the lower of its two levels, and it costs 4.00 - 18 x 0.12 = 1.8 us. Together 10.0. My bound of 12 held it; the value taken was little over half.
- *Handover and last pair.* I let six steps on other engines hide behind 36 matmuls, and left out that the last pair's set is split right ahead of its use (2.7 us even without the sums).
- *"DMA moves the same bytes ... nothing".* The bytes were the same, the place in the queue was not: 5.2 us into the convolution.
- *The last feed-forward, "+1.4".* Measured 19.0: it has the gated, wide and opening terms of the others, and its narrow blocks take 8.1 to 8.8 us of 7.6 though nothing is published (7.5 and 7.6 for the last two in short_sums).
- *Attention, "nothing":* 7.7 us, in code that is unchanged, and 7.2 of them go with the lower granted clock shown above. No engine has more to do there, and some of it may be the short execution that was profiled before.

By runs, the rival "the waits add up" (45 us per feed-forward, 2519) had the better size and the wrong reason: freed of POOL's reads the fixed orders cost 19.4 us a feed-forward, and the port 35.7, which is by chance about what I had for both. The prediction added one price for two costs that come on top of each other. "Whole rows as holds" (2588) fell: a waiting operation is let in 0.14 us before the other's row ends, as in [rows 5, 6], and the sum it gives is 43 us too high.

## What to carry to other kernels

Count the port demand of DVE and POOL before moving work onto POOL, and allow for its order: here 20.3 us of demand, by the holds of the prediction, filled 22.6 us as written, 24.4 in an earlier start (with the lower clock that came with it) and 21.6 at best. Each DVE operation that meets a row of POOL operations waits for a whole one, so short ones on the path lose most. Look at the granted clock of the same stretch before putting a loss down to waits. Where a trace names one wait, ask what stands behind it in the same round; here five reorders of named waits gave nothing, since the waits end together. A tile laid over memory that is now busy longer moves its load in the queue, and everything queued behind it.

## What the runs showed of the hardware that was not expected

- A POOL memset of 1024 columns (0.96 us) costs DVE nothing, a POOL copy of as many (1.04 us) costs 17 us a feed-forward: the difference is that it reads.
- The same sums, started earlier with the same demand, made the kernel slower (393.2 to 409.4 us a period), some 13 of the 16 us through the granted clock (0.95 for 0.99).
- Taking 2.4 us per pair from the engine that is busy 91% of the stretch (DVE, 356 of 393) changed nothing for the better (396.8).
- Gaps of TensorE and the clock after them: in the second feed-forward of the changed kernel a gap of 6.7 us was followed by 4 us at 0.50, and the gaps of up to 1.9 us by none. In two_buffers most of the gaps of 2.7 us were followed by 3.4 us at 0.50. In memset_sums a gap of 3.2 us wasn't, and one of 3.0 us was, 1.5 us after its end; the mean of that period still rounds to 1.00.
